# Reordering the VectorE prelude and the TensorE transposes of a chunked RWKV-7 mixer

**Profile.** The page is one execution under the profiler, slowest core; times in us unless marked ns, Lnnn a source line. Parts: engine busy times, 40 slices in busy tenths (PEclk is TensorE's granted clock), DMA queues, the critical chain, the costliest instruction groups (busy, mean ns, idle before and its releaser), DMA issues.

```text
span 2338.8 us, 41980 instructions
## 1 busy us (share of the span) xinstructions
PE 2117.1 (91%) x18130; PEld 1477.8 (63%) x18130; DVE 1119.4 (48%) x2007; ACT 693.0 (30%) x1057; POOL 221.1 (9%) x104
## 2 busy tenths in 40 slices
PE   7979797979899999888899999989899999699995
PEld 5464646464347899665678888868455687466663
DVE  4445453535766655245467773353545634511113
ACT  2323232321221222354343332252244522411111
POOL 0020202020000000000133344410000000000001
PEclk9999999999999999999999999999999999799997
DMA  8201010104547665002323332353120223489994
GB/s 262 77 18 55 4 55 4 55 15 137 161 157 228 189 189 154 28 1 89 92 73 90 98 100 81 99 102 94 32 86 10 73 90 101 182 317 404 416 420 177
DMA packets 215537, 293.07 MB, mean 125 GB/s; under 512 B 7304, under 2 KB 191536, under 8 KB 207184
## 3 DMA queue, kind: packets, MB, share of 16 engines
q1 hardware_dynamic: 210784, 274.85, 34.8%
q0 software_dynamic: 2288, 7.44, 1.5%
q10 hardware_dynamic: 2304, 8.39, 0.9%
HBM read 279.84 MB, written 10.81 MB: 124 GB/s over the span
## 4 chain that ended last, share of the span: by engine, by line
PE 76%; DMA 7%; DVE 7%; ACT 4%; issue 4%; SPq 1%; POOL 0%; POOLq 0%; DVEq 0%; ACTq 0%
PE ps L680 12%; PE ps L1152 10%; PE ps L993 8%; PE ps L961 6%; PE ps L781 6%; DMA ring<-in_w_up 5%; PE ps L1183 5%; PE ps L1359 3%; PE ps L1211 3%; PE ps L1017 3%; PE ps L1047 2%; PE ps L874 2%; PE ps L1063 2%; PE ps L1134 2%; PE ps L1075 2%
## 5 line engine op out<-in xcount | busy, mean ns | idle before, releaser
L680 PE MATMUL ps<-hT,ring 128*128 128x512 f32 (+1 forms) x480 | 213.8, 602 | 3.1 <-ACT hT L1447 2.4
L781 PE MATMUL ps<-arena 64*64 64x64 f32 x6144 | 133.2, 227 | 52.9 <-issue 28.9
L1947 POOL TENSOR_TENSOR w_low<-ring,w_high 128x2048 fp32r<-128x2048 f32 x22 | 101.8, 4627 | 815.6 <-ACT w_high L1691 815.6
L680 PEld LDWEIGHTS ps<-hT,ring 128*128 128x128 f32 (+1 forms) x480 | 90.2, 190 | 120.9 <-issue 118.5
L781 PEld LDWEIGHTS ps<-arena 64*64 64x64 f32 x6144 | 116.8, 138 | 68.1 <-issue 55.8
L1152 PE MATMUL ps<-h_high,w_low 128*128 128x512 f32 x352 | 140.8, 400 | 5.7 <-DVE h_low L2387 5.7
L1152 PE MATMUL ps<-h_high,w_high 128*128 128x512 f32 x352 | 140.8, 400 | 0.0
L1152 PE MATMUL ps<-h_low,w_high 128*128 128x512 f32 x352 | 139.3, 396 | 0.0
L2274 DVE CUSTOM_DVE_ANT_0 arena<-ps,arena 128x256 f32<-128x256 f32 (+3 forms) x160 | 67.0, 468 | 125.1 <-PE ps L1063 125.0
L1359 PE MATMUL ps<-ring,arena 128*64 128x256 f32 x960 | 115.3, 385 | 7.2 <-DMA ring<-in_w_up 7.2
L1477 ACT ACTIVATE arena<-ps 128x512 f32<-128x512 f32 x104 | 60.7, 597 | 167.8 <-PE ps L781 167.4
(11 more groups left out here) (420 smaller groups left out, 4392.7 us busy)
## 6 DMA issues: line engine op xcount, KB each, us to landing
ring<-in_w_in SPq DMA_DIRECT2D x54, 1024.0 KB, 5.4
arena<-in_w_ada SPq DMA_DIRECT2D x80, 512.0 KB, 4.3
arena<-in_w_down SPq DMA_DIRECT2D x32, 1024.0 KB, 9.9
ring<-in_w_gate SPq DMA_DIRECT2D x30, 1024.0 KB, 9.4
ring<-in_w_up SPq DMA_DIRECT2D x30, 1024.0 KB, 10.0
ring<-in_w_up SPq DMA_DIRECT2D x44, 512.0 KB, 4.6
ring<-in_w_down SPq DMA_DIRECT2D x8, 1024.0 KB, 5.0
y_scratch<-arena ACTq DMA_DIRECT2D x16, 512.0 KB, 7.3
```

What stands on the lines that cost most here:

```text
L680: mm = pe.matmul(dst, w[:, k, hf * P:hf * P + width], rhs(k), start=(start and k == 0), stop=(stop and k == kts - 1))
L781: mm = pe.matmul(ps[o, bank + s, c % 4 * C:c % 4 * C + C], tmp[s][l][r, cc], eye64[r] if x is eye64 else tmp[s][x][r, cc], start=(i == 0), ...
L1947: pool.tensor_tensor(W_LOW[:, slot_, :], ring[:, slot_, :], W_HIGH[:, j % 2, :].bitcast(F32), ALU.subtract).then_inc(w_low, 1)
```

**Old kernel.**

| what | value |
|---|---|
| median of 3 runs | 2346.77 us (2340.76 to 2349.61) |
| profiled execution | 2340.76 us, span 2338.8 us |
| PE busy | 2117.1 us (91%) |
| DVE busy | 1119.4 us (48%) |
| ACT busy | 693.0 us (30%) |
| POOL busy | 221.1 us (9%) |
| mean granted TensorE clock | 0.968 |

**Reference program.**

```python
def rwkv7_mixer(z, mu, w0, w2, a0, a2, g2, k_k, k_a, r_k, lnx_w, lnx_b):
    z = z + (z_prev - z) * mu
    r, k, v, w_low, a_low, g_low = jnp.split(z, ...)
    decay = jnp.exp(-jnp.exp(w_log))          # w_log from w0 + tanh(w_low) @ w2
    a = jax.nn.sigmoid(a0 + a_low @ a2)
    k_mod = k * (1.0 + (a - 1.0) * k_a)
    kk = heads(k * k_k)
    kk = kk / jnp.maximum(jnp.sqrt(jnp.sum(kk * kk, axis=-1, keepdims=True)), 1e-12)

    def step(state, inp):
        r_t, w_t, k_t, v_t, aa_t, bb_t = inp
        sa = jnp.einsum('bhvk,bhk->bhv', state, aa_t)
        state = state * w_t[:, :, None, :] + sa[..., None] * bb_t[:, :, None, :] + v_t[..., None] * k_t[:, :, None, :]
        return state, jnp.einsum('bhvk,bhk->bhv', state, r_t)
    _, y = lax.scan(step, state0, (r, decay, k_mod, v, -kk, kk * a))
    ...
    bonus = (jnp.sum(r_h * k_h * r_k, axis=-1, keepdims=True) * v_h).reshape(b, s, c)
    return ((y + bonus) * g).astype(z.dtype)
```

**Modification.** The two bonus jobs stand ahead of tbh and tat in the job list, and tbh and tat move behind tv and ab, so that ScalarE's and VectorE's products alternate. VectorE's prelude is cut in two loops: the first adds the previous token to r, makes the modified k and the bonus product and signals; the second adds the previous token to v and does the steps with the decays, whose last one signals. TensorE waits for that last signal ahead of ab, behind the bonus jobs and tv.

```diff
-JOBS = [("lora", 0, "A"), ("lora", 1, "A"), ("ssq", 0, "D"), ("ssq", 1, "D")]
-JOBS += [(n, g, "A") for n in ("tbh", "tat") for g in range(2)]
-JOBS += [("bonus", 0, "D"), ("bonus", 1, "D")]
-FRONT = [("tv", "A"), ("ab", "D"), ("tkh", "A"), ("abT", "D"), ("T1", "A"), ("akT", "D"), ("rbT", "D"), ("rkT", "D")]
+JOBS = [("lora", 0, "A"), ("lora", 1, "A"), ("ssq", 0, "D"), ("ssq", 1, "D"), ("bonus", 0, "D"), ("bonus", 1, "D")]
+FRONT = [("tv", "A"), ("ab", "D"), ("tbh", "A"), ("abT", "D"), ("tat", "A"), ("akT", "D"), ("tkh", "A"), ("rbT", "D"),
+         ("T1", "A"), ("rkT", "D")]
...
                 projected(m, 0, 4)
                 projected(m, 1, 5)
-                pe.wait_ge(chan, 6 * q + 6)
-                product(q, "tbh", [(5, eye64)])
-                product(q, "tat", [(6, eye64)], crossed=False)
                 for s in range(2):
                     pe.wait_ge(chan, 6 * q + 3 + s)
                     job(q, "bonus", s, lambda bank: pe.matmul(ps[:, bank, :], headones, tmp[s][10], start=True, stop=True))
                 pe.wait_ge(freed["D"], BEFORE["rkv"]["D"] + 6 * q + 6)
                 product(q, "tv", [(2, eye64)])
+                pe.wait_ge(chan, 6 * q + 6)
                 product(q, "ab", [(6, 4)])
+                product(q, "tbh", [(5, eye64)])
+                product(q, "abT", [(4, 6)])
+                product(q, "tat", [(6, eye64)], crossed=False)
+                product(q, "akT", [(8, 6)])
                 product(q, "tkh", [(3, eye64)])
-                product(q, "abT", [(4, 6)])
+                product(q, "rbT", [(4, 0)])
                 product(q, "T1", [(2, eye64)], after=("ab",))
-                product(q, "akT", [(8, 6)])
-                product(q, "rbT", [(4, 0)])
                 product(q, "rkT", [(8, 0)])
...
-                for name, d in (("tbh", 9), ("tat", 7), ("tv", 1), ("tkh", 10), ("T1", 3)):
+                for name, d in (("tv", 1), ("tbh", 9), ("tat", 7), ("tkh", 10), ("T1", 3)):
                     empty_copied(q, name, lambda g: work(d, g))
...
                 for s in range(2):
                     made_wait(q, "ssq", s)
                     ts(tmp[s][10], ps[:, job_bank("ssq", s), :], 1e-24, None, ALU.max).then_inc(emptD, 1)
+                    add_previous(2 + s)
...
                     lk.done(tt(t_[1], t_[1], t_[10], ALU.mult))
-                    lk.done(tt(t_[4], t_[4], t_[9], ALU.mult))
+                    complete(3 + s)
+                    lk.done(stt(t_[10], t_[0], col("r_k", j), t_[1], ALU.mult, ALU.mult))
+                    tt(t_[4], t_[4], t_[9], ALU.mult).then_inc(chan, 1)
+                for s in range(2):
+                    t_ = tmp[s]
+                    add_previous(4 + s)
+                    dve.wait_ge(chan, 6 * q + 3 + s)
                     dve.wait_ge(decay, 8 * q + 3 * s + 3)
                     lk.done(stt(t_[6], t_[9], -1.0, t_[6], ALU.mult, ALU.mult))
                     lk.done(tt(t_[4], t_[4], t_[8], ALU.mult))
                     lk.done(tt(t_[8], t_[1], t_[8], ALU.mult))
+                    lk.done(tt(t_[0], t_[0], t_[7], ALU.mult))
                     lk.done(dve.tensor_copy(PLS[s], chunks(t_[7])[:, :, C - 1]))
                     lk.done(tt(chunks(t_[5]), chunks(t_[4]), bc(PLS[s], C), ALU.mult))
-                    lk.done(tt(chunks(t_[3]), chunks(t_[8]), bc(PLS[s], C), ALU.mult))
-                for s in range(2):
-                    add_previous(2 + s)
-                    complete(3 + s)
-                    stt(tmp[s][10], tmp[s][0], col("r_k", 2 * q + s), tmp[s][1], ALU.mult, ALU.mult).then_inc(chan, 1)
-                for s in range(2):
-                    dve.wait_ge(chan, 6 * q + 3 + s)
-                    tt(tmp[s][0], tmp[s][0], tmp[s][7], ALU.mult).then_inc(chan, 1)
-                for s in range(2):
-                    add_previous(4 + s)
+                    tt(chunks(t_[3]), chunks(t_[8]), bc(PLS[s], C), ALU.mult).then_inc(chan, 1)
                 complete(6)
```

**Outcome.** Change in run time: +0.84%.

The changed kernel takes 2362.95 us (median; 2360.66 to 2365.3), the kernel before 2346.2 us in the same rounds (2338.95 to 2349.61). The change costs 16.75 us or 0.7% by these medians. The ratio of the means, with all 23 measured executions of the changed kernel (median 2364.12 us), is 1.0084, 95% interval [1.0069, 1.0099], which stands for 16 to 23 us.

The account below looks back on a forecast made before the run. TensorE's path in block one's recurrent mixer was taken as the bound: 1.7 us late tv plus 3.4 us for four jobs less 0.4 us gives 4.7 us a group, 19 us for four: 2366 us, range 2354 to 2376.

Parts of the forecast that it names:

- The main cause: In the mixer, VectorE's chain ends at about 234.0 us; bonus evictions behind it hold tv until about 235.0, not 233.33.
- The rival: Behind the bonus, better alternation makes 20 jobs take 0.65 us each: 2343 us in all; faster by over 0.5%: chance 0.05.
- The wait: In VectorE's chain, the second v addition waits for the scaled last projection until about 228.7 us; half the chain follows.
- both additions for v: In the kernel before, of VectorE's arithmetic only the two v additions stand behind the last projection.
- The start of tv: On TensorE behind the bonus sums: tv starts at about 235.0 us instead of 233.33, 1.7 us late per group.
- Four more jobs behind it: Behind tv, the four tbh and tat jobs formerly done ahead cost 3.4 us per group, at 0.85 us each.
- the alternation: In the mixer's jobs, ScalarE's and VectorE's evictions alternate better, which gives back about 0.4 us per group.
- That nothing behind absorbs a late start: Behind the mixer's front part, later stages wait for the product chain's end, so the 19 us stay in full.

**Why the prediction was right in direction and size, and where its steps missed.**

The forecast was 2366 us, 19 us slower; measured were 2362.95 us, 16.75 us slower. Below, tv is the transpose of v, the first product behind the bonus sums, and y2 the first job of the levels, behind all jobs of the front part.

**The main cause stands.** The forecast was that the cut prelude ends behind the last projection and that the bonus evictions behind it, in VectorE's order, hold back TensorE's first transposes. The trace has it so: in each of the four rounds TensorE does nothing for 5.07 us behind the bonus sums, until VectorE, which is busy with the late prelude, evicts them. The late prelude is the cause of the whole loss: with the old prelude put back and the new job order kept, the kernel took 2344.36 us, a ratio of 1.0007 [0.9994, 1.0021] to the kernel before, and the idle stretches of 5.07 us shrank to 0.75 us. The new prelude with the old job order took 2375.05 us; there the first transposes waited for the prelude's last signal itself, 24.4 us in all. Which part of the loss is the evictions' under the new order no run tells: the second product, ab, waits for the last signal too, and that came at 238.46 us in round q = 1, only 0.75 us ahead of tv's start.

**The rival was added up wrong.** The strongest case for a gain was that ScalarE and VectorE alternate so well that a job takes 0.65 us. Its 20 jobs would take 13 us behind a start that is 1.7 us late, against 13.7 us for the old 16 jobs (233.33 to 247.0): each group would end 1 us later and not 1 us earlier, about 2351 us in all and not 2343. Even by its own terms it gave no gain. It fell besides: with the old prelude and the new order a job took 0.90 us, no less than the 0.88 us before.

**The wait was named too narrowly.** The forecast took the second addition for v, which waits for the last projection, as what sets the chain's end. With the v additions moved out of the chain the kernel still took 2359.98 us, 3 us less. What the forecast missed is the second addition for r: put ahead of the arithmetic on k, it held VectorE idle for 6.99 us until the fourth projection was scaled, so that the chain behind it had only about 1 us to spare. With both moved, the time was 2346.61 us, the level of before; with r alone moved, tv started at 6.79 us behind the last projection, no earlier than in the changed kernel. The start of tv came out nearly right all the same because, with both waits in place, the one for v is the last to end. A smaller slip: the forecast had both additions for v behind the last projection in the kernel before, where only the second was (228.69 us; the first came at 225.50).

**The terms of the sum, per round.**

- The start of tv was forecast 1.7 us later than before; it was 6.78 - 5.48 = 1.3 us.
- Four more jobs behind it were put at 3.4 us, less 0.4 us for the alternation: 3.0 us. In the kernel with the old prelude and the new order, where the front part ran at the full clock, the 20 jobs took 18.0 us against 14.1 us for 16: 3.9 us. The 0.85 us a job came from one round; the mean of the four before is 0.88 us, with the new order it was 0.90 us, and the alternation gave nothing back.
- Left out was the clock. Behind 5.07 us without work TensorE's granted clock was 0.50, the 1.2 GHz level, and the same 20 jobs took 18.9 us: 1.0 us more. With TensorE kept busy through the idle stretch, so that the clock was 1.00 in all 20 jobs, they took 18.3 us: 0.65 us of the 1.0 are the clock's, and the rest is open. Together this is 6.1 us a round in the trace, where 4.7 us were forecast.

Four rounds of that are 24.5 us, and the pair of traces differs by 25.1 us, while the medians differ by 16.75 us and the interval of the ratio stands for 16 to 23 us. The gap between traces and medians is that of the executions that were profiled: the one of before was 5.4 us faster than its median, the one of the changed kernel 2.75 us slower. Where in the kernel executions of one program differ by so much was not found. The forecast of the total is thus nearer to the medians than its terms are to the trace, and that is in part luck: it had 4.7 us a round where the trace has 6.1.

**That nothing behind absorbs a late start** held in the traces: the section of the mixer grew by 27.2 us in the trace, and the stages behind it took 2 us less.

**What to carry to other kernels.**

An in-order engine that shares one instruction list between waits for a producer and arithmetic of its own should do first whatever needs nothing new; a wait that is moved ahead of such work can turn into delay of all that follows. When two such waits stand in one chain, undoing either may show almost nothing (3 us and none here, 16 us for both), so undo both before acquitting them. Read a reorder by where each signal lands against the time at which the leading engine has ended its own work: here the old prelude ended 2.2 us ahead of that time, the new one 6.1 us behind it. And add up a rival as carefully as the forecast.

**What the runs showed of the hardware.**

TensorE's granted clock was 1.00 ahead of a stretch of 5.07 us without work, 0.82 on average within it and 0.50 behind it, and 64 records of 64x64 products then took 1.98 us instead of 1.39. With 4.3 us of useless matmuls in that stretch the clock stayed at 1.00 there, but more of the low clock fell into the later products of the four rounds (34.1 us against 17.1), and the mixer's section took as long (503.2 us against 503.3). Whether the low clock had moved there or fell there by chance, one trace does not tell; keeping the engine busy was no gain here.

The granted clock also differs between executions where the program does not: one stretch of equal work behind the mixer took 75.9 us at a mean clock of 0.96 in the changed kernel's trace, 78.4 us at 0.91 in that of the kernel before, and 78.6 us at 0.89 in that of the kernel with the r additions moved. No edit reached that stretch. Whether chance sets the clock there, or the moment at which the stretch begins, no run tells.
